# Head pairs of the sample group: where a decay product stands, a dropped copy, GpSimd's order and one stage list

**Trace summary.** How to read it: one execution, slowest core, us unless ns; L and a number is a source line. 1 busy time by engine, 2 the same in 40 slices (tenths; PEclk the granted TensorE clock), 3 DMA queues, 4 the chain that set the end, 5 groups by cost and what they waited for, 6 DMA issues and landing times.

```text
span 1418.1 us, 43711 instructions; the slowest of 8 cores (1394.2 to 1418.1 us)
## 1 busy us (share of the span) xinstructions
PE 1098.8 (77%) x16232; PEld 900.9 (64%) x16232; DVE 956.6 (67%) x1904; ACT 751.9 (53%) x1567; POOL 206.3 (15%) x323
## 2 busy tenths in 40 slices
PE   6884265655745378789899989899999989988976
PEld 6883154534522357678677777677777777867855
DVE  0010144556452388889888888788888988988874
ACT  1000012212322487887777767768777877667452
POOL 0001013154120002102112102010200200200200
PEclk9965585666658699899999999999999999999989
DMA  9999823676414555257477467557557647636655
GB/s 217 206 214 160 166 71 46 120 124 111 125 31 148 208 152 142 78 164 224 129 226 217 135 194 239 158 168 251 167 159 251 197 114 232 217 105 204 201 157 195
DMA packets 134827, 234.81 MB, mean 166 GB/s; under 512 B 43002, under 2 KB 44347, under 8 KB 134060
## 3 DMA queue, kind: packets, MB, share of 16 engines
q1 hardware_dynamic: 130720, 210.68, 48.6%
q0 software_dynamic: 1152, 18.12, 9.6%
q10 hardware_dynamic: 2748, 3.21, 0.8%
HBM read 236.37 MB, written 31.85 MB: 189 GB/s over the span
## 4 chain that ended last, share of the span: by engine, by line
PE 43%; DVE 24%; issue 13%; ACT 8%; DMA 7%; SPq 2%; DVEq 1%; POOL 1%; ACTq 0%; POOLq 0%
PE pv L196 28%; PE pa L196 14%; DVE sb_acc L188 3%; DMA sb_stg<-wblk 3%; DVE sb_nd L178 2%; SPq L1610 2%; DMA sb_wf<-w_ada 1%; ACT L205 1%; DVE sb_gt L188 1%; DVE sb_TT L178 1%; DVE pv L178 1%; ACT sb_junk L205 1%; DMA sb_wr<-wblk 1%; DMA sb_XY<-n 1%; DVE sb_PTp L188 1%
## 5 line engine op out<-in xcount | busy, mean ns | idle before, releaser
L196 PE MATMUL pv<-sb_hTp,sb_wr 128*128 128x256 bf16 x1984 | 243.7, 279 | 6.1 <-issue 2.0
L196 PEld LDWEIGHTS pv<-sb_hTp,sb_wr 128*128 128x128 bf16 x1984 | 193.3, 100 | 40.6 <-issue 12.3
L196 PE MATMUL pa<-sb_hTp,sb_wr 128*128 128x256 bf16 x1152 | 141.9, 279 | 10.1 <-issue 4.4
L196 PEld LDWEIGHTS pa<-sb_hTp,sb_wr 128*128 128x128 bf16 x1152 | 110.9, 100 | 30.9 <-issue 15.0
L205 ACT ACT_TABLE_LOAD x62 | 79.5, 1283 | 61.7 <-DVE sb_acc L188 23.2
L188 DVE SCALAR_TENSOR_TENSOR sb_acc<-sb_QKr,sb_pconv,sb_acc 128x256 f32<-128x256 f32 x192 | 93.8, 529 | 10.3
L196 PE MATMUL pv<-sb_sT,sb_wf 128*128 128x17 f32 x384 | 79.5, 366 | 4.8 <-DMA sb_wf<-w_ada 4.1
L196 PEld LDWEIGHTS pv<-sb_sT,sb_wf 128*128 128x128 f32 x384 | 79.2, 321 | 5.1 <-issue 5.1
L178 DVE TENSOR_TENSOR sb_TT<-sb_TT,pv 128x256 bf16<-128x256 bf16 x128 | 53.9, 421 | 22.5 <-DVE sb_TT L178 4.3
L205 ACT ACTIVATE sb_NN<-pa 128x512 bf16<-128x512 f32 (+1 forms) x110 | 58.6, 545 | 8.4 <-PE pa L196 8.3
L178 POOL TENSOR_TENSOR sb_Hm<-sb_Ht,sb_pLt 128x260 f32<-128x260 f32 x32 | 24.7, 771 | 251.0 <-DVE sb_Hp L178 251.0
(11 more groups left out here) (570 smaller groups left out, 2875.4 us busy)
## 6 DMA issues: line engine op xcount, KB each, us to landing
sb_wr<-wblk SPq DMA_DIRECT2D x272, 512.0 KB, 4.7
wblk<-wblk_in POOLq DMA_DIRECT2D x34, 512.0 KB, 11.5
sb_stg<-wblk SPq DMA_DIRECT2D x34, 512.0 KB, 6.8
sb_wf<-w_ada SPq DMA_DIRECT2D x24, 512.0 KB, 10.4
sb_xh<-xall SPq DMA_DIRECT2D x16, 512.0 KB, 5.7
sb_xp<-xall SPq DMA_DIRECT2D x16, 512.0 KB, 5.1
y<-sb_xp SPq DMA_DIRECT2D x16, 512.0 KB, 2.9
sb_HsR<-S SPq DMA_DIRECT2D x8, 256.0 KB, 17.1
```

The source lines that it names most:

```text
L196: return pe.matmul(out, lhsT=lhsT, rhs=rhs, start=start, stop=stop, skip_group_check=True)
```

**Timings so far.**

| | before |
|---|---|
| median of three runs | 1420.19 us (1419.52 to 1425.0) |
| span of the profiled execution, slowest core | 1418.1 us (cores: 1394.2 to 1418.1) |
| PE / DVE / ACT / POOL busy | 77% / 67% / 53% / 15% |
| pairs of the samples, 233 to 412 us: DVE busy | 56, 57, 57 and 56% in four stretches |
| the same: PE busy | 66, 57, 58 and 69% |
| the same: granted TensorE clock | 0.65, 0.65, 0.61 and 0.56 |

**Task.**

```python
def step(S, inp):                                   # RWKV-7, per head, 8 steps
    rt, dt, kt, vt, kkt, at = inp
    sk = jnp.einsum('bhij,bhj->bhi', S, kkt)
    S = S * dt[:, :, None, :] - sk[..., :, None] * (kkt * at)[..., None, :] + vt[..., :, None] * kt[..., None, :]
    return S, jnp.einsum('bhij,bhj->bhi', S, rt)
...
s = jnp.einsum('bhtd,bhsd->bhts', qc, kc) * w_ts    # mLSTM, one chunk of 8
num = jnp.einsum('bhts,bhsd->bhtd', s, vc) + w_in[..., None] * jnp.einsum('bhij,bhtj->bhti', C, qc)
den = jnp.sum(s, axis=-1) + w_in * jnp.einsum('bhj,bhtj->bht', n, qc)
h = num / jnp.maximum(jnp.abs(den), jnp.exp(-m_t))[..., None]
C_new = dec[..., None, None] * C + jnp.einsum('bhs,bhsi,bhsj->bhij', ws, vc, kc)
n_new = dec[..., None] * n + jnp.einsum('bhs,bhsj->bhj', ws, kc)
```

**Patch.** VectorE's nd moves from m7 to m2. r6 reads the masked product straight from ATb, so GpSimd's copy (stage r4) goes. GpSimd's D moves to r3b, and mb and mkk come before Hn and mw; its DMA copies keep their numbers and follow mkk and mw. The stage list is written out by hand in one order for both branches, and the load of the next pair's S is issued at r9 instead of r5.

```diff
 def pe_S_r6(k, hp, lev):
+    curT = [cur[:, 1, e, :] if lev else s.ATb[:, e, 0:128] for e in range(2)]
     ...
-        pe.wait_ge(*m.at("NMp", 0, hp))
+        pe.wait_ge(*RV.emptied("ATb", 0, hp))
     ...
-        i = mm(pe, pa[...], cur[:, 1, e, :], xc[...])
+        i = mm(pe, pa[...], curT[e], xc[...])
 def dve_S_m2(k, hp):
     ...
+    tt(v, k.nd[:], k.n0T[:], k.decsel[:, :, hp], ALU.mult).then_inc(*V.put("nd", hp))
 def dve_S_m7(k, hp):
-    tt(v, k.nd[:], k.n0T[:], k.decsel[:, :, hp], ALU.mult).then_inc(*V.put())
     pb = RV.take(v)[:, 0, :]
-    v.wait_ge(*V.last)
+    v.wait_ge(*m.at("nd", hp))
     tt(v, k.XY[:, 1200:1216], k.nd[:], pb[:, 0:16], ALU.add).then_inc(*V.frees(RV))
-def pool_S_r4(k, hp):
-    g.wait_ge(*RV.emptied("ATb", 0, hp))
-    cp(g, s.NM[0][:, 1, :, :], s.ATb[:, :, 0:128]).then_inc(*G.put("NMp", 0, hp))
-    if hp < 3:
-        pool_casts(k, (23, 29, 34)[hp])
+def pool_S_r3b(k, hp):
     g.wait_ge(*m.at("KS", 0, hp))
     if hp:
         g.wait_ge(*m.at("PhiT", hp - 1))
     tt(g, k.Hr.D[:], ...).then_inc(*G.put("D", hp))
+def pool_S_r8k(k, hp):
     g.wait_ge(*RA.emptied("KBt", 0, hp))
     ...
     tt(g, s.mb[:], ...)
     tt(g, s.mkk[:], ...)
     if hp < 3:
-        pool_casts(k, (26, 32, 36)[hp])
+        pool_casts(k, (23, 29, 34)[hp])
 def pool_S_m3(k, hp, s0):
     ...
         tt(g, k.mw[:], ...).then_inc(*G.put("mw", hp))
+        if hp < 3:
+            pool_casts(k, (26, 32, 36)[hp])
 def sp_samples(k):
-        elif name == "r5" and at[0] < 3:
+        elif name == "r9" and at[1] and at[0] < 3:
             sp_S_state(k, "S", at[0] + 1)
 def sample_order():
-        rw += [("r1", hp)] if hp else []
-        rw += [("r2", hp), ("r3", hp), ("r3b", hp), ("r9", hp, 0), ("r4", hp), ("r9", hp, 8), ("r5", hp), ("r8k", hp), ("r6", hp, 0), ("r6", hp, 1), ("r6", hp, 2)]
-        rw += [("r7", hp), ("r8", hp), ("r11", hp), ("r10", hp, 0), ("r12", hp), ("r10", hp, 8)]
-        ml += [("m1", hp), ("m2", hp), ("m3", hp, 0), ("m3", hp, 8), ("m4", hp), ("m7", hp), ("m5", hp), ("m6", hp), ("m8", hp)]
-    both = sorted([((i + 0.5) / len(rw), 0, it) ...] + [((i + 0.5) / len(ml), 1, it) ...])
+        pairs += [("r1", hp)] if hp else []
+        pairs += [("m1", hp), ("r2", hp), ("m2", hp), ("r3", hp), ("r3b", hp), ("m3", hp, 0), ("r9", hp, 0), ("r4", hp), ("r8k", hp), ("r5", hp), ("m3", hp, 8), ("r9", hp, 8)]
+        pairs += [("r6", hp, 0), ("r6", hp, 1), ("m4", hp), ("r6", hp, 2), ("r7", hp), ("m7", hp), ("r8", hp), ("m5", hp), ("r11", hp), ("r10", hp, 0), ("m6", hp), ("r12", hp), ("r10", hp, 8), ("m8", hp)]
```

More of the change, by code:

```diff
@@ L565, in pe_S_r6 @@
     else:
-        pe.wait_ge(*m.at("NMp", 0, hp))
+        pe.wait_ge(*RV.emptied("ATb", 0, hp))
     pa = RV.fill(pe, "X", 0, hp, lev + 1)[:, 0, :]
     for e in range(2):
-        i = mm(pe, pa[:, 128 * e:128 * e + 128], cur[:, 1, e, :], xc[:, 128 * e:128 * e + 128])
+        i = mm(pe, pa[:, 128 * e:128 * e + 128], curT[e], xc[:, 128 * e:128 * e + 128])
     i.then_inc(RV.full, 1)
@@ L573, in pe_S_r6 @@
         for e in range(2):
-            mm(pe, pp4[:, 0, e, :], cur[:, 1, e, :], cur[:, 0, e, :])
-            i = mm(pe, pp4[:, 1, e, :], cur[:, 0, e, :], cur[:, 1, e, :])
+            mm(pe, pp4[:, 0, e, :], curT[e], cur[:, 0, e, :])
+            i = mm(pe, pp4[:, 1, e, :], cur[:, 0, e, :], curT[e])
         i.then_inc(RA.full, 1)
@@ L1515, in pool_prologue @@
     pool_casts(k, 20)
-def pool_S_r4(k, hp):
-    g, m, G, RV, s = k.nc.gpsimd, k.m, k.G, k.RV, k.SETS[0]
-    g.wait_ge(*RV.emptied("ATb", 0, hp))
-    cp(g, s.NM[0][:, 1, :, :], s.ATb[:, :, 0:128]).then_inc(*G.put("NMp", 0, hp))
-    if hp < 3:
-        pool_casts(k, (23, 29, 34)[hp])
-def pool_S_r8k(k, hp):
-    g, m, G, RA, s = k.nc.gpsimd, k.m, k.G, k.RA, k.SETS[0]
+def pool_S_r3b(k, hp):
+    g, m, G, s = k.nc.gpsimd, k.m, k.G, k.SETS[0]
     g.wait_ge(*m.at("KS", 0, hp))
@@ L1532, in pool_S_r8k @@
     tt(g, k.Hr.D[:], k.idh[:].unsqueeze(1).to_broadcast([128, 16, 64]), s.pLt[:, 0:16].unsqueeze(2).to_broadcast([128, 16, 64]), ALU.mult).then_inc(*G.put("D", hp))
+def pool_S_r8k(k, hp):
+    g, m, G, RA, s = k.nc.gpsimd, k.m, k.G, k.RA, k.SETS[0]
     g.wait_ge(*RA.emptied("KBt", 0, hp))
@@ L1700, in sample_order @@
     order = [("sh",), ("vt",), ("r1", 0), ("shl",), ("gates",)]
-    rw, ml = [], []
+    pairs = []
     for hp in range(4):
-        rw += [("r1", hp)] if hp else []
-        rw += [("r2", hp), ("r3", hp), ("r3b", hp), ("r9", hp, 0), ("r4", hp), ("r9", hp, 8), ("r5", hp), ("r8k", hp), ("r6", hp, 0), ("r6", hp, 1), ("r6", hp, 2)]
-        rw += [("r7", hp), ("r8", hp), ("r11", hp), ("r10", hp, 0), ("r12", hp), ("r10", hp, 8)]
-        ml += [("m1", hp), ("m2", hp), ("m3", hp, 0), ("m3", hp, 8), ("m4", hp), ("m7", hp), ("m5", hp), ("m6", hp), ("m8", hp)]
-    rw, ml = rw + [("rend",)], ml + [("mend",)]
+        pairs += [("r1", hp)] if hp else []
+        pairs += [("m1", hp), ("r2", hp), ("m2", hp), ("r3", hp), ("r3b", hp), ("m3", hp, 0), ("r9", hp, 0), ("r4", hp), ("r8k", hp), ("r5", hp), ("m3", hp, 8), ("r9", hp, 8)]
+        pairs += [("r6", hp, 0), ("r6", hp, 1), ("m4", hp), ("r6", hp, 2), ("r7", hp), ("m7", hp), ("r8", hp), ("m5", hp), ("r11", hp), ("r10", hp, 0), ("m6", hp), ("r12", hp), ("r10", hp, 8), ("m8", hp)]
+    pairs += [("mend",), ("rend",)]
     order += [("cv",), ("qk",), ("tap", 0), ("tap", 1), ("cvs", 0), ("tap", 2), ("cvs", 1), ("tap", 3), ("cvs", 2), ("cs",), ("tm", 1), ("tm", 2), ("tm", 3), ("if",), ("g4",)]
-    both = sorted([((i + 0.5) / len(rw), 0, it) for i, it in enumerate(rw)] + [((i + 0.5) / len(ml), 1, it) for i, it in enumerate(ml)])
-    return order + [it for _, _, it in both]
+    return order + pairs
 CHUNKED = ("A", "L", "T", "W", "U", "H", "Y")
@@ L3077, in pool_program @@
     pool_prologue(k)
-    sample = {"r4": pool_S_r4, "r8k": pool_S_r8k, "tap": pool_S_tap, "m3": pool_S_m3}
+    sample = {"r3b": pool_S_r3b, "r8k": pool_S_r8k, "tap": pool_S_tap, "m3": pool_S_m3}
     for name, *at in k.sorder:
```

**After the run.** The kernel now needs 0.56% less time.

The changed kernel takes 1411.45 us (median of 20 runs, 1400.25 to 1423.66) against 1420.31 for the kernel before (20 runs, 1410.69 to 1456.89). The ratio is 0.9944 with a 95% interval of 0.9923 to 0.9965: 8 us faster (5 to 11), where 21 was forecast. Both medians hold a few runs in which one die ran at a lower clock; the ratio leaves them out.

A forecast was written before the change was run, and what follows sets the result against it. In the head-pair stage, about 180 us, no engine is full and one chain of waits through the pairs sets the time. 31 us freed less 10 us of costs gives 21 us, so 1399 us, between 1388 and 1415.

The forecast's parts named there:

- Step 1: Sample group's head pairs: nd in m2 and two sb_st operations no longer wait for GpSimd, freeing 7.5 + 9.9 + 10.0 + 4 = 31 us.
- Step 2: Each pair: r5 ahead of the second transposes and m4's 64 matmuls between r6 steps cost 2 us, 8 in all.
- Step 3: First pair: m2 now holds r3 until n0 has landed, costing 2 us more.
- Step 4: Next pair's C and n0: their load waits for Hn, about 5 us later, so n0 may land late; a danger outside the sum.
- Step 5: Behind the pairs: the prompt just starts earlier, so the sum of 21 us carries to the kernel's time.
- The forecast's own way to the other side: Each pair waits 9 us for late n0 and C, new order's 10 us stay: about 1428 us; slower by over 0.5%: 0.06.

**Why the prediction was wrong.**

Four starts of operations on VectorE serve as marks below, as means over the eight cores: n0T, when n0 has come in; KS, early in each pair; PhiT, later in each pair; and MGb, in the tail behind the pairs.

**The outcome.** The kernel gained 8 us instead of 21. The main cause is the small load of n0. It landed late, behind S and C and beside weight copies, and in the new stage list the whole RWKV branch stood behind it: from PhiT to the next KS three pairs took 79.4 us instead of 70.5, and with the weight copies taken out of the pairs 71.0.

The parts outside the stage list are worth 27 us by the times: with the old list (and the load of S back at r5) and everything else left, the kernel took 0.9809 of the time before. The new list gives about 19 of them back (9 to 29 by the two intervals). The marks account for 12.5 of these: 5.1 us from the first n0T to the first KS, 5.4 us from the first pair's KS to the fourth's, and 2.0 us from there to MGb. The other 6 lie ahead of the first n0T (2.5) and behind MGb (3.9), where the code is the same in both and where other runs differ by as much; they are no effect that these runs show. Moving nd alone took 0.9898 of the time before, 14.5 us less: by the ratios more than the whole change, though the two intervals overlap.

**Step 1, the stalls add up to 31 us: mis-sized, 25.8.** The mechanism was right. VectorE is kept from operations with two SBUF operands while GpSimd works, and moving nd ahead of GpSimd's run took its rows of 7.5 to 10 us down to 0.18 us. By the marks, KS to PhiT fell by 22.2 us in three pairs (77.7 to 55.5) and 3.6 in the fourth. But moving nd alone brought only 9.8 us of the 22.2: the stall passed to an operation on 128x2 elements, 6.21 us in one row, against 0.16 us where GpSimd was done. The other half came with GpSimd's new order (mb and mkk sooner) and the dropped copy, which were not tried apart. The forecast counted nearly the whole of it under the rows of nd, so that its sum was near the truth for a mixture of reasons. The Trainium skill states the rule (SBUF — State Buffer, Who interferes with whom): `tensor_tensor` "has no 2-port mode, but with both inputs in SBUF it contends with GpSimd's reads". The trace agrees: nd stood for 10 us beside GpSimd's products, and the 6.21 us are a scalar_tensor_tensor with both inputs in SBUF.

**Step 2, the new order costs 2 us a pair: right in TensorE's part, wrong at the end of it.** In the second and third pair the new list made the way from KS to RqT, an operation shortly ahead of PhiT, nearly 4 us longer (13.5 to 17.3 in the second). r5 ahead of the second transposes and m4 between the r6 steps are the forecast's reasons for it; they were not tried one by one. m4's 64 matmuls, priced at 2.05 us, took 2.88 in the mean, at a granted clock of 0.68; before it was 2.17 us at 0.95. PhiT ahead of m5 won the time back: KS to PhiT in three pairs is 55.9 us with the old list and 55.5 with the new. So up to PhiT these 8 us of the sum were not lost.

**Step 3, m2 ahead of r3 costs 2 us in the first pair: 4.7.** From n0T to KS before and after the change: -2.7 and +2.0 us. With m2 put back behind r3b, 2.3 us of it came back.

**Step 4, the step that failed: the late n0 was told as a danger and left out of the sum.** From PhiT to the next KS the changed kernel takes 79.4 us in three pairs against 70.5 before, 8.9 lost. The load of n0 lands behind those of S and C, its issue takes 27.07 us, and TensorE sits idle before m2 for 9.64 and 9.92 us in the slowest core (8.4 and 5.6 in the mean of all; before the change, nothing). With the weight copies taken out of the pairs the issue took 0.95 us and the stretch 71.0. The forecast had the sign and the place, but looked for the cause in Hn, 5 us later. C for the next pair was indeed asked for 5 us later in the second and third pair, but less than 1 us later in the first, and the wait behind that one was the longest. With Hn made sooner C was asked for 3 us sooner in every pair, and from the first pair's KS to the fourth's it took 136.2 us instead of 135.1.

Three things met. GpSimd's second batch of copies came 7 us behind the first, where in the kernel before it was 16. That is a part of the cause: with the second batch held back to 24 us behind KS, the way from the first pair's KS to the fourth's took 130.9 us instead of 135.1, where it took 127.6 without any copies. The pairs had become shorter: in the kernel before, n0's issue for the second pair ended up to 44 us behind KS in one core, and m2 didn't wait, as the pair took 50. And m2 stands ahead of r3, so that all of the RWKV branch waits for n0: with m2 behind r3b the kernel was about 5 us faster (2.3 of them ahead of the first KS and 2.7 from there to the fourth), though the two intervals overlap a little. With all copies started ahead of D no m2 waited for n0, but TensorE stopped in the middle of rows of matmuls for 4.5 us a core, and the way from the first KS to the fourth still took 133.9 us.

**Step 5, the prompt just starts sooner: almost.** Of the 3.6 us that the fourth pair gains up to PhiT, 1.0 is left at the tail's MGb (69.5 to 68.4 from KS). 2.0 us more lie in the prompt's part, within what it moves by itself.

Together: 25.8 - 4.7 - 8.9 - 2.6 - 2.0 = 7.6 us; the mean span of the eight cores fell by 7.7 (1408.5 to 1400.8). The forecast's own way to the other side had a wait for n0 in it, of 9 us a pair; its sum for three waiting pairs is 1399 + 27 = 1426 us, not 1428.

**What stays open.** The new list costs 12.5 us by the marks and the place of m2 about 5 of them; which of its other moves costs the rest was not tried. Why the first batch of copies alone still delays n0 in some cores, and not in others, is open too.

**What to carry to other kernels.**

When a tiny operation shows microseconds because another engine holds something, look up what stands next in line with the same need: the stall moves there. Here only half of the time came free until the holder was moved as well. When a stage gets shorter, check every load that was hidden by its length, count what shares the DMA engines with it, and put the wait for a small late load behind the work that doesn't need it. A list that mixes two branches mechanically can be better than one written by hand: here it kept the wait for n0 behind some work of the other branch.

**What the runs showed of the hardware.**

A VectorE operation that waits for GpSimd is not always let in between two GpSimd instructions. In the kernel before, nd of the third pair started at 339.8 us and stood through the ends of mw (340.80), D (342.65) and mb (346.23) up to that of mkk (349.81). In the fourth pair the first operation on sb_st was let in after 1.73 us, between mb and mkk, and the next one stood for 3.47 us until mkk ended.

The second 64 transposes of 64x64 of a pair ran mostly at half the clock in the new order. In the changed kernel they stand behind r5, for which TensorE waits 1.96 us for VectorE, and it has idled for 0.8 us about 1 us ahead of that; with the old list they follow r4 at once, and TensorE had idled for no more than 0.24 us in the 5.7 us ahead of them. Busy times by stretch, first with the old list (core 4), then in the changed kernel (core 6), second pair (columns: PE, PEld, DVE, ACT and POOL busy, granted clock, DMA share, GB/s):

```profile
276.00:278.20 2.20, 2.08 (x64) 1.97 (x64) 2.17 (x4) 0.87 (x2) 2.08 (x1) 1.00 0.05 11
```

```profile
279.90:281.70 1.80, 0.00 (x0) 0.00 (x0) 1.62 (x3) 0.00 (x0) 1.80 (x1) 0.50 0.01 5
281.70:286.00 4.30, 4.24 (x70) 3.87 (x70) 1.80 (x3) 0.10 (x1) 4.30 (x2) 0.50 0.01 4
```

The granted clock is 1.00 (2.4 GHz) in the first and 0.50 (1.2 GHz) in the others. The same 32 matmuls on TensorE's timeline in these two cores, old list and new:

```profile
276.06 1.15 PE L196 MATMUL pa<-sb_k_ident,sb_HsR 64*64 64x64 f32 x32 [0.24 <-ACT sb_KBt L205]
```

```profile
283.88 1.92 PE L196 MATMUL pa<-sb_k_ident,sb_HsR 64*64 64x64 f32 x32
```

Over all cores a group of 32, first and second transposes together, takes 1.6 to 1.7 us in the three kernels with the old list and 1.9 in those with the new one: 16 groups, about 4 us a core. It is 1.9 us too with the copies taken out of the pairs, where no m2 of the later pairs waits for n0, so it is not the late n0 that keeps the clock low there; that it is the short idle times is read from their place, not tried by itself. The Trainium skill (TensorE: Matmul & The Clock Gate, Part 1) has these two clocks and says that the gate follows how busy TensorE has been; the rows agree.

Copies started by GpSimd can delay small loads on SyncE's queue by tens of microseconds: the issue of 8 KB of n0, behind 1 MB of S and C in 256-byte rows, took 27.07 us beside six copies in one core and 0.95 us beside none. Over eight cores that issue ended 40 to 44 us behind KS beside them and 15 to 18 without.
